# Exponentials kept in PSUM for VectorE, and the chunk-sum products placed later, in a two-layer Mamba-2 / gMLP kernel

### Which function is being tuned?

```python
def ssd_chunked_scan(x, dt, a_neg, bm, cm, h0):
    acs = jnp.cumsum(dt * a_neg, axis=2)
    tril = jnp.tril(jnp.ones((A_CHUNK, A_CHUNK), dtype=bool))
    seg = acs[:, :, :, None] - acs[:, :, None, :]
    lmat = jnp.exp(jnp.where(tril[:, :, None, None], seg, -jnp.inf))
    xdt = x * dt[..., None]
    cb = jnp.einsum("bcign,bcjgn->bcijg", cm, bm)
    y_diag = jnp.einsum("bcijg,bcijgr,bcjgrp->bcigrp", cb, lmat, xdt)
    decay_end = jnp.exp(acs[:, :, -1:] - acs)
    chunk_states = jnp.einsum("bcjgn,bcjgr,bcjgrp->bcgrpn", bm, decay_end, xdt)
    chunk_decay = jnp.exp(acs[:, :, -1])
    def step(h, inp):
        dec, st = inp
        return h * dec[..., None, None] + st, h
    h_final, h_in = lax.scan(step, h0, ...)
    y_off = jnp.einsum("bcign,bcigr,bcgrpn->bcigrp", cm, jnp.exp(acs), h_in)
    return (y_diag + y_off).reshape(b, L, G, R, P), h_final
```

### Which lines change?

ScalarE writes the exponentials back into the same PSUM bank from which it reads the exponents, and VectorE reads them there; the two SBUF tiles L are gone, and so is the wait of the exponential for the multiplication of the step before. The bank is now registered as read only when `MT` is written. TensorE issues the first chunk sum of a step behind `chunk_y`, where it stood between `chunk_front` and `chunk_carried`; the second stays near the step's end. VectorE takes the second chunk sum of a step in the next step, right behind `chunk_carried`, where it took it at the step's own end.

```diff
--- before.py
+++ after.py
@@ -202,7 +202,6 @@
         upper = A.off
         zs.append(gates_z())
         sets.append(group_set())
-        L = two(lambda: A.f32(512))
         MT = {d: two(lambda: A.bf(512).rearrange("p (r i) -> p r i", r=4)) for d in "fb"}
         xdt = two(lambda: A.bf(512).rearrange("p (d x) -> p d x", d=2))
         CBm = {d: A.f32(512) for d in "fb"}
@@ -592,12 +591,12 @@
                     block_squares((n - 7) // 12, (n - 7) % 12 // 4)
                 if 0 <= n < 48:
                     chunk_front(n)
-                for g, k in states_at(n)[0:1]:
-                    state(g, k)
                 if 0 <= n < 48:
                     chunk_carried(n)
                 if 1 <= n <= 48:
                     chunk_y(n - 1)
+                for g, k in states_at(n)[0:1]:
+                    state(g, k)
                 if 0 <= a < 4:
                     if st == 0:
                         raw(a, 0, 1)
@@ -818,9 +817,8 @@
                 g, i = n // 12, n % 12
                 for di, d in enumerate("fb"):
                     e.wait_ge(*of("ex", g, d, i))
-                    if n:
-                        e.wait_ge(*of("MT", (n - 1) // 12, d, (n - 1) % 12))
-                    e.activation(L[di], ps[bank_of[("ex", g, d, i)]], AF.Exp).then_inc(*up("act_scan", "read", ("ex", g, d, i)))
+                    b = ps[bank_of[("ex", g, d, i)]]
+                    e.activation(b, b, AF.Exp).then_inc(*up("act_scan", "L", g, d, i))
 
             def chunk_carried(n):
                 g, i = n // 12, n % 12
@@ -1204,11 +1202,12 @@
                     a.then_inc(*up("dve_scan", "read", ("cb", g, blk)))
                     e.wait_ge(*of("read", ("cb", g, blk)))
                 for di, d in enumerate("fb"):
-                    e.wait_ge(*of("read", ("ex", g, d, i)))
+                    e.wait_ge(*of("L", g, d, i))
                     if n >= 2:
                         e.wait_ge(*of("yd", (n - 2) // 12, (n - 2) % 12))
-                    e.scalar_tensor_tensor(MT[d][i % 2], L[di].rearrange("p (r i) -> p r i", r=4), 1.0,
+                    e.scalar_tensor_tensor(MT[d][i % 2], ps[bank_of[("ex", g, d, i)]].rearrange("p (r i) -> p r i", r=4), 1.0,
                                            CBm[d][:, q * 128:(q + 1) * 128].unsqueeze(1).broadcast_to([128, 4, 128]), ALU.min, ALU.mult).then_inc(*up("dve_scan", "MT", g, d, i))
+                    C.at[("read", ("ex", g, d, i))] = C.at[("MT", g, d, i)]
 
             def chunk_carried(n):
                 g, i = n // 12, n % 12
@@ -1245,6 +1244,8 @@
                 a, st = n // 12 + 1, n % 12
                 if 1 <= n <= 48:
                     chunk_carried(n - 1)
+                for g, k in states_at(n - 1)[1:2]:
+                    state(g, k)
                 if n >= 5 and n % 4 == 1:
                     block_y((n - 5) // 12, (n - 5) % 12 // 4)
                 if n >= 8 and n % 4 == 0:
@@ -1261,8 +1262,6 @@
                     branch_gate(st - 3)
                 if 0 <= a < 4 and st == 8:
                     tokens(a, 2)
-                for g, k in states_at(n)[1:2]:
-                    state(g, k)
             block_out(3, 2)
```

### What did one profiled run look like?

How to read it: one execution, slowest core, us unless ns; L and a number is a source line. 1 busy time by engine, 2 the same in 40 slices (tenths; PEclk the granted TensorE clock), 3 DMA queues, 4 the chain that set the end, 5 groups by cost and what they waited for, 6 DMA issues and landing times.

```text
span 1372.3 us, 18462 instructions; the slowest of 8 cores (1364.2 to 1372.3 us)
## 1 busy us (share of the span) xinstructions
PE 1008.9 (74%) x5620; PEld 493.4 (36%) x5715; DVE 717.4 (52%) x1001; ACT 463.1 (34%) x758; POOL 519.6 (38%) x444
## 2 busy tenths in 40 slices
PE   0466888876166776686677656288888899999995
PEld 0233445443022332333333222144444444444442
DVE  4144356532365544644654479254555655555675
ACT  2111223222365555455455544122333411111222
POOL 0007745552456346336434355142223100000376
PEclk9888999988589997788788755599999999999998
DMA  9928678688552210211022044673222964441133
GB/s 173 247 76 141 120 130 135 105 164 189 119 148 64 37 25 16 48 19 25 26 40 41 16 73 107 131 207 123 93 77 24 256 105 50 53 53 17 51 149 122
DMA packets 102957, 130.16 MB, mean 95 GB/s; under 512 B 42088, under 2 KB 85608, under 8 KB 98768
## 3 DMA queue, kind: packets, MB, share of 16 engines
q0 software_dynamic: 36032, 48.21, 24.6%
q1 hardware_dynamic: 66832, 80.78, 20.1%
HBM read 141.79 MB, written 35.38 MB: 129 GB/s over the span
## 4 chain that ended last, share of the span: by engine, by line
PE 50%; DVE 15%; DMA 13%; issue 9%; ACT 7%; POOL 4%; SPq 1%; DVEq 1%; POOLq 0%; ACTq 0%
PE ps L646 11%; PE ps L699 11%; PE ps L395 6%; PE ps L486 4%; DMA arena<-wbr 4%; PE ps L519 4%; DMA arena<-ada 3%; PE ps L666 3%; DVE arena L1210 3%; DMA arena<-ltD 2%; POOL arena L1379 2%; PE ps L500 2%; DVE arena L1187 2%; PE ps L546 2%; ACT arena L823 1%
## 5 line engine op out<-in xcount | busy, mean ns | idle before, releaser
L646 PE MATMUL ps<-arena 128*128 128x512 bf16 x752 | 173.7, 387 | 20.7 <-DMA arena<-ltD 19.8
L699 PE MATMUL ps<-arena 128*128 128x512 bf16 x749 | 173.9, 383 | 4.5 <-DVE arena L1337 3.5
L1210 DVE SCALAR_TENSOR_TENSOR arena<-arena 128x512 bf16<-128x512 f32 x96 | 95.3, 1033 | 120.2 <-ACT arena L823 110.6
L395 PE MATMUL ps<-arena 128*128 128x512 bf16 x561 | 134.3, 394 | 29.9 <-DMA arena<-wbr 15.5
L1536 POOL TENSOR_TENSOR arena<-arena 128x1024 f32<-128x1024 f32 x24 | 56.3, 2347 | 194.8 <-ACT arena L918 194.8
L646 PEld LDWEIGHTS ps<-arena 128*128 128x128 bf16 x768 | 76.2, 100 | 117.0 <-issue 29.0
L486 PE MATMUL ps<-arena 128*128 128x512 bf16 x370 | 100.3, 425 | 16.2 <-DVE arena L1164 7.4
L1082 DVE SCALAR_TENSOR_TENSOR arena<-arena,ps 128x256 bf16<-128x256 f32 (+1 forms) x32 | 57.2, 1879 | 103.6 <-ACT arena L749 97.1
L1462 POOL TENSOR_TENSOR arena<-arena 128x512 bf16<-128x512 bf16 x48 | 56.9, 1185 | 137.3 <-PE ps L578 137.1
L699 PEld LDWEIGHTS ps<-arena 128*128 128x128 bf16 x768 | 73.2, 98 | 85.7 <-issue 7.5
L666 PE MATMUL ps<-arena 128*128 128x512 bf16 x375 | 87.2, 382 | 17.8 <-ACT arena L933 17.3
(11 more groups left out here) (190 smaller groups left out, 1748.5 us busy)
## 6 DMA issues: line engine op xcount, KB each, us to landing
arena<-ada POOLq DMA_DIRECT2D x12, 1024.0 KB, 13.3
arena<-xin SPq DMA_DIRECT2D x16, 512.0 KB, 14.2
arena<-wout POOLq DMA_DIRECT2D x8, 1024.0 KB, 13.0
arena<-wug POOLq DMA_DIRECT2D x16, 512.0 KB, 5.9
cD<-arena SPq DMA_DIRECT2D x8, 784.0 KB, 5.9
arena<-cD SPq DMA_DIRECT2D x8, 784.0 KB, 6.4
arena<-wbr POOLq DMA_DIRECT2D x8, 768.0 KB, 16.2
arena<-ltD SPq DMA_DIRECT2D x12, 512.0 KB, 5.3
```

Of the source, the lines that this page charges most:

```text
L395: m = e.matmul(b, w[:, k, j * 128:(j + 1) * 128], hT[:, k, tb * 512:(tb + 1) * 512], start=(k == 0), stop=(k == 7))
L646: m = e.matmul(b, V[:, c, kt, :] if L_ else ltt[c % 3][:, kt, :], w[:, k, :], start=(kt == 0), stop=(kt == 15))
L699: m = e.matmul(b, w[:, k, (1 - j) * 128:(2 - j) * 128], hT[:, k, tb * 512:(tb + 1) * 512], start=(k == 0), stop=(k == 7))
L1210: e.scalar_tensor_tensor(MT[d][i % 2], L[di].rearrange("p (r i) -> p r i", r=4), 1.0, CBm[d][:, q * 128:(q + 1) * 128].unsqueeze(1).broadc ...
```

### What were the times without the change?

| | before |
|---|---|
| median of 3 runs | 1400.62 us (1376.72 to 1454.59) |
| profiled execution, its own time | 1374.15 us |
| its span (slowest core, core 6) | 1372.3 us |
| PE (matmul) busy | 1008.9 us (74%) |
| DVE (VectorE) busy | 717.4 us (52%) |
| POOL (GpSimd) busy | 519.6 us (38%) |
| ACT (ScalarE) busy | 463.1 us (34%) |
| chain that ended last | PE 50%, DVE 15%, DMA 13%, issue 9%, ACT 7%, POOL 4% |

### What did the forecast say?

It took the 48 scan steps to be bound by the chain of waits between TensorE, ScalarE and VectorE, no engine full. From 1376.72 us, 16 - 6 + 5 = 15 us less gave about 1362, set at 1366 us, range 1340 to 1396.

### Faster or slower?

Change in run time: -2.2%.

| | before | after |
|---|---|---|
| median | 1388.67 us (4 runs, 1373.21 to 1454.59) | 1346.22 us (4 runs, 1343.08 to 1348.3) |
| ratio after / before | | 0.9777, 95% interval 0.9757 to 0.9797 |
| span of the profiled execution | 1372.3 us | 1346.2 us |
| VectorE busy | 717.4 us | 686.0 us |
| GpSimd busy | 519.6 us | 500.3 us |

The kernel became faster by 2.2%, about 31 us (0.0223 x 1373, the shortest time of before). Medians of before are pulled up by executions in which a part of the chip ran slower; the ratios leave those out.

What follows compares the result with a forecast made beforehand.

Steps and rivals of the forecast that it cites:

- The sum: Whole kernel: 16 us gained, 6 us lost, 5 us won back, 15 us less than the lowest measured 1376.72 us.
- The contention: Multiplication into MT, slowed by GpSimd over SBUF: 32 us of VectorE's work gone, some 16 us off the end.
- the other two terms of the exponentials' part: Twelve last steps: 6 us lost to a matmul put into the loop, about 5 of 9 us of exponentials' waiting won back.
- The bank held longer: TensorE can't write exponents until the previous chunk's MT is done: free behind filler, 6 us lost in twelve last steps.
- The dropped wait: Twelve last steps: exponentials no longer wait 9.1 us for MT, about 5 us of it won back.
- The feared case: TensorE waits for MT at the head of all 48 steps: 48 us against 16 us gained, about 1409 us.
- The moved chunk sums: Group boundaries: carried terms start earlier, but VectorE hands on the second state later; zero, give or take 5 us.

### Why was the prediction right in its direction and too small in its size?

**The forecast against the result.** The forecast was 1366 us, between 1340 and 1396 us, with a change within 2% the likeliest (0.66) and more than 2% faster at 0.25. Measured were 1346.22 us and 2.2% faster. The time lies in the range, but near its lower end, and the less likely of the two outcomes came. The sum foresaw 15 us less; about 31 us were measured.

**The main cause of the measured outcome.** The kernel took 0.9777 of its time (about 31 us less) mostly because VectorE's multiplication of the exponentials no longer reads two SBUF tensors while GpSimd works. Before, its 96 instructions took from 0.68 to 4.15 us, 1.03 us on average: 1.24 us where GpSimd was busy for at least half of their length, 0.69 us where it was idle or nearly so. With the exponentials in PSUM all of them took 0.68 to 0.69 us. That part alone, with both moves of the chunk sums undone, took 0.9861 of the time (0.9833 to 0.989), some 19 of the 31 us. The two moves together, on top of it, gave the other 11 to 12 us (0.9861 - 0.9777 = 0.0084).

**The contention: the mechanism was right, its size nearly so.** The forecast read from the spread of one instruction's durations that 32 us of VectorE's work would go, and took it that 16 us of these lay on the path. Measured were 33 us of work (95.3 to 62.0 us). That half of it lay on the path was a guess beyond what the chain showed (41 of 95 us, which would give 14 us). With the other two terms of the exponentials' part, 6 us lost and 5 us won back, the forecast for it was 15 us; this part alone measured 19 us (15 to 23 by the interval). No run separates the three terms from each other.

**The bank held longer: its price was over-estimated.** The forecast charged the last twelve steps, which have no filler, with 6 us for TensorE's wait for the multiplication, and gave 5 us back for ScalarE's dropped one. TensorE waited once, for 3.2 us, in all 48 steps, and the last twelve steps went from 65.0 to 58.3 us, with or without the moves. The feared case, in which TensorE waits at the head of all 48 steps and the kernel becomes slower, did not come. Before, a multiplication could take up to 4.15 us, and now none takes more than 0.69 us, so it can be done by the time the bank is wanted; no run tests this by itself. The dropped wait is not what gained: with the exponentials in SBUF and two tiles in turn, so that ScalarE's wait fell from 9.1 to 1.2 us, the shortest time was 1377.42 us against 1371.59 us before, and the cores with a granted clock of 0.87 or more took 1366.3 us on average against 1364.4 us.

**The moved chunk sums: this step failed.** The forecast put them at zero, give or take 5 us; on top of the PSUM part they gave 11 to 12 us, of which 3.7, 3.5 and 3.1 us lie in the three stretches that have filler. It looked for an effect of each move by itself, and by itself each has none: with TensorE's move alone the kernel took 0.9858, with VectorE's alone 0.9878, with neither 0.9861 of before, and with both 0.9777. The traces show one place for it, the third of the twelve steps of a head group. There, with the exponentials in PSUM, TensorE, which goes in order, waited 2.19 us at a chunk sum for bank 7 where that stood in front, with or without VectorE's move. With only TensorE's move, the chunk sum stood behind the product for y, and TensorE waited 2.57 us at the carried product for bank 6 instead, because VectorE read that bank only behind its update by the other chunk sum. Only with both moved did TensorE pass both places and wait 1.29 us, later. With VectorE's move kept only in the first two steps of each group, the median was 1341.58 us and the scan took 387.0 us, against 387.3 us with the move everywhere, so the gain of VectorE's move sits there; the ratio of that run, 0.9806 (0.9745 to 0.9867), is too wide to show it alone.

**The clock was left out of the sum.** The granted clock over each of the three stretches with filler was 0.84 of full speed with neither move, and 0.87, 0.86 and 0.87 with both. In the second and third of them, with equal counts of matmuls, TensorE's busy time fell by 1.9 us each, of the 3.5 and 3.1 us that were gained. In the third step of the second group the eight filler matmuls behind the wait took 3.17 and then 1.89 us; in the fifth step sixteen took 4.86 and then 3.61 us, and the step 8.2 and then 7.0 us. So more than half of what the moves gained lies in matmuls that ran less of their time at 1.2 GHz and more at 2.4 GHz, and not in the wait itself, which fell by 0.9 us. The Trainium skill, "TensorE: Matmul & The Clock Gate", section "HAM oscillation — how this bites in real kernels", tells how idle gaps between batches of matmuls put the next batch on the throttled clock. The traces agree only in part. With neither move, the batch behind the 2.19 us wait ran slow. But with VectorE's move alone, after the same 2.19 us, seven such matmuls took 1.90 us, and the two steps behind them had a clock of 0.82 and 0.80. And with both moves but the exponentials in SBUF the wait was 1.53 us, and those two steps ran at 0.80 each. So the length of this one wait does not settle the clock. That the shorter wait caused the higher clock is not shown; no run changed the clock by itself.

**What stays open.** The moves alone, with the exponentials in SBUF, took 0.9907 of the time, with an interval of 0.9854 to 0.996; by the cores with a granted clock of 0.87 or more they gave 10.6 us. In that run's trace only 7.7 us of it lie in the scan, 3.9 us of them in the last twelve steps and 0.1 us in the second stretch (119.4 against 119.5 us): there the third step is shorter (8.6 against 10.0 us), and the fourth and fifth at a clock of 0.80 and 0.80 give it back. Where the rest lies was not settled. Nor was it measured apart how much of the 19 us came through VectorE's shorter work and how much through GpSimd's, which lost 19 us of busy time in the same change.

### What carries over to other kernels?

When an instruction's mean is far above its median, lay its durations beside the busy time of the engine that shares its memory access before calling it a matter of work. An operand that comes from PSUM anyway can stay there: here that freed VectorE from GpSimd for the price of holding a bank until VectorE had read it, which was one wait of 3.2 us. And when several waits of one in-order engine lie close together, moving one may only hand the idle time to the next, as each move did here, so they have to be moved, and measured, together as well as apart; in the account of what such a move is worth, look at the clock of the matmuls behind it.

### What did the runs show of the hardware?

- A 128x512 float32 exponential from PSUM into the same PSUM bank took 579 ns, into SBUF 596 ns; in place was no slower.
- VectorE's multiplication with one PSUM and one SBUF operand had a spread of 16 ns over 96 instructions in a scan in which GpSimd was busy 171 of 387 us; with two SBUF operands the spread was 3470 ns, in a scan in which GpSimd was busy 189 of 416 us.
- GpSimd gained as well: its 48 multiplications for `xdt` fell from 1185 to 1058 ns on average, and VectorE's first instruction of the update of a running state, which reads two SBUF tensors in both kernels, from 1046 to 843 ns over the 32 of them in the scan; why the latter fell was not settled.
- The fifth step of the second group took 8.2 us at a granted clock of 0.79 and 7.0 us at 1.00; its sixteen filler matmuls took 4.86 and 3.61 us.
- The clock after a wait was not the same each time: behind 2.19 us of idle TensorE, eight 128x512 matmuls took 3.17 us in one kernel, and seven took 1.90 us in another.
